# Host-laid vectors, constants and bias; first output weights split a stage earlier; neighbour sums on VectorE

**Profiler page.** One profiled execution on the slowest core, in us unless ns is written; L12 is line 12 of the kernel. 1 busy time (PEld: TensorE's weight loads), 2 busy tenths in 40 slices (PEclk: granted clock), 3 DMA queues, 4 the chain that ended last, 5 costly groups with the idle time before them and its releaser, 6 DMA issues. The chain is left out here.

```text
span 4467.6 us, 108489 instructions
## 1 busy us (share of the span) xinstructions
PE 4079.3 (91%) x47874; PEld 3470.3 (78%) x47874; DVE 2157.8 (48%) x3506; ACT 1387.1 (31%) x2945; POOL 1344.8 (30%) x933
## 2 busy tenths in 40 slices
PE   5999798999999997899948888888868999999999
PEld 5889567888888886788747777777757888888888
DVE  4662462353352442546747777777743253242351
ACT  3331472211111112234435555555532211011111
POOL 3111233211111113422145566566523311111111
PEclk8999899999999998999979999999979999999999
DMA  4222433212213113122232222222143212313213
GB/s 124 70 79 73 119 93 110 69 38 85 85 38 116 55 44 107 60 79 71 94 100 78 67 80 80 67 81 75 51 147 106 91 38 65 104 36 97 74 37 108
DMA packets 399059, 356.42 MB, mean 80 GB/s; under 512 B 62912, under 2 KB 370112, under 8 KB 396544
## 3 DMA queue, kind: packets, MB, share of 16 engines
q1 hardware_dynamic: 389888, 345.60, 25.0%
q10 hardware_dynamic: 8704, 3.88, 0.4%
HBM read 247.16 MB, written 102.24 MB: 78 GB/s over the span
## 5 line engine op out<-in xcount | busy, mean ns | idle before, releaser
L423 POOL TENSOR_TENSOR f_wlow<-f_raw,f_whigh 128x1024 fp32r<-128x1024 f32 (+1 forms) x152 | 359.9, 2368 | 1677.2 <-ACT f_whigh L512 1677.2
L492 PE MATMUL f_ps<-fx_hh,f_whigh 128*128 128x512 f32 (+1 forms) x2112 | 530.4, 359 | 0.0
L492 PE MATMUL f_ps<-fx_hl,f_whigh 128*128 128x512 f32 (+1 forms) x2112 | 529.3, 359 | 0.0
L492 PE MATMUL f_ps<-fx_hh,f_wlow 128*128 128x512 f32 (+1 forms) x2112 | 528.7, 358 | 0.0
L512 ACT ACTIVATE f_whigh<-f_raw 128x1024 fp32r<-128x1024 f32 (+1 forms) x152 | 156.6, 1030 | 891.9 <-PE f_ps L492 864.4
L492 PEld LDWEIGHTS f_ps<-fx_hl,f_whigh 128*128 128x128 f32 x2112 | 349.4, 189 | 65.5
L492 PEld LDWEIGHTS f_ps<-fx_hh,f_whigh 128*128 128x128 f32 x2112 | 349.4, 189 | 65.0
L492 PEld LDWEIGHTS f_ps<-fx_hh,f_wlow 128*128 128x128 f32 x2112 | 349.0, 189 | 65.3
L579 DVE TENSOR_TENSOR f_xo<-f_ps,f_xo 128x512 f32<-128x512 f32 x168 | 90.7, 596 | 625.7 <-PE f_ps L492 593.6
L492 PE MATMUL f_ps<-mo_oh,f_whigh 128*128 128x512 f32 (+1 forms) x1440 | 362.6, 360 | 25.4 <-POOL f_wlow L423 25.4
L492 PE MATMUL f_ps<-mo_ol,f_whigh 128*128 128x512 f32 (+1 forms) x1440 | 360.0, 358 | 0.0
(11 more groups left out here) (291 smaller groups left out, 8496.0 us busy)
## 6 DMA issues: line engine op xcount, KB each, us to landing
f_xo<-xres SPq DMA_DIRECT2D x64, 640.0 KB, 3.9
xres<-f_xo SPq DMA_DIRECT2D x48, 640.0 KB, 2.9
f_raw<-in_ffn_w_gate SPq DMA_DIRECT2D x44, 512.0 KB
f_raw<-in_ffn_w_up SPq DMA_DIRECT2D x44, 512.0 KB
sc_rk<-rkvl SPq DMA_DIRECT2D x80, 256.0 KB
rkvl<-ri_ot SPq DMA_DIRECT2D x28, 640.0 KB
f_raw<-in_ffn_w_down SPq DMA_DIRECT2D x32, 448.0 KB
qkv_raw<-in_na_w_qkv SPq DMA_DIRECT2D x24, 512.0 KB, 5.5
```

The lines of the kernel that those rows point to most:

```text
L423: nc.gpsimd.tensor_tensor(wlow[:, m % 2, 0:kt], raw[:, 0:kt], whigh[:, m % 2, 0:kt].bitcast(F32), ALU.subtract).then_inc(cut_lo, 1)
L492: last = nc.tensor.matmul(ps[:, m % 2, n, 0:count], w[:, m % 2, k], x[:, k, t0:t0 + count], start=(k == 0 and w is whigh and x is xh), sto ...
```

**Starting point.**

| what | before |
|---|---|
| median of the timed runs | 4458.7 us |
| profiled execution: time, span | 4469.37 us, 4467.6 us |
| mean granted TensorE clock | 0.964 of full speed |
| busy share PE, PEld, DVE, ACT, POOL | 91%, 78%, 48%, 31%, 30% |
| ScalarE's cut of a weight tile, GpSimd's difference (means) | 1.03 us, 2.37 us |
| gate: ScalarE's wait for the gate weights | 20.5 us |
| gate: VectorE's wait for ScalarE's split of them | 27.9 us |
| RWKV inputs: VectorE's waits at the blend for GpSimd's sums | 2.9 us in two |

**Computes.**

```python
def _trunk(x, ...):
    for i in range(DEPTH):                       # DEPTH = 2
        hn = _rms(x, norm_mix[i])
        if i % 2 == 0:
            x = x + neighbourhood_attention(hn, na_w_qkv, na_w_o, na_q_gain, na_k_gain, na_rpb)
        else:
            out, v_first = rwkv7_mixer(hn, ...)
            x = x + out
        x = x + conv_ffn(_rms(x, norm_ffn[i]), ffn_w_gate[i], ffn_w_up[i], ffn_conv_w[i], ffn_conv_b[i], ffn_w_down[i])

def neighbourhood_attention(h, w_qkv, w_o, q_gain, k_gain, rpb):
    ...
    sc = jnp.where(mask, q . k + bias(rpb), NEG_INF)     # 8 x 16 window on the token grid
    p = jax.nn.softmax(sc, axis=(-2, -1))
    return (p . v) @ w_o

def rwkv7_mixer(h, ..., mu, w_r, w_k, w_v, w_o, w0, w1, w2, a0, a1, a2, g1, g2, k_k, k_a, r_k, ln_w, ln_b):
    xx = 0.5 * (previous token + next token) - h
    xr, xw, xk, xv, xa, xg = (h + xx * mu[i] for i in range(6))
    r, k, v = xr @ w_r, xk @ w_k, xv @ w_v
    g = sigmoid(xg @ g1) @ g2
    decay, a = ...                               # from tanh(xw @ w1) @ w2 + w0 and (xa @ a1) @ a2 + a0
    y = both directions of the recurrence over tokens, summed
    yn = per-head norm of y * ln_w + ln_b
    return ((yn + bonus) * g) @ w_o
```

**Change tried.** All parameter vectors by channel, the convolution's weights, the query and key gains, the constants of attention, scan and gate, and attention's bias windows are arranged by the host, so that each is read by one load with long rows. The first two weight tiles of each output product are loaded and split in the stage ahead (attention, gate), in buffers that outlive it. In the RWKV inputs the neighbour sums go from GpSimd to VectorE, and the two token ends to ScalarE. In the gate the first `y` tile is loaded in three token groups, and the gate's inputs share memory with the third buffers of `y` and of the bonus.

```diff
-EARLY = 10
+EARLY = 3
...
-                with nc.allow_non_contiguous_dma("gain by channel"):
-                    sp.dma_start(g[:], gain.rearrange("(k p) -> p k", p=P)).then_inc(gain_in, 16)
+                sp.dma_start(g[:], gain).then_inc(gain_in, 16)
...
+class FirstWeights:
+
+
+    def __init__(self, nc, ph, w):
+        self.nc, self.view = nc, w.rearrange("(k p) n -> p k n", p=P)
+        self.raw = ph.sb("raw", [P, KT, P])
+        self.whigh = ph.sb("whigh", [P, 2, KT, P], F32R)
+        self.wlow = ph.sb("wlow", [P, 2, KT, P], F32R)
+        self.w_in, self.cut_hi, self.cut_lo = (nc.alloc_semaphore(f"{ph.name}_{x}") for x in ("w_in", "cut_hi", "cut_lo"))
+
+    def kept(self):
+        return self.raw, self.whigh, self.wlow, self.w_in, self.cut_hi, self.cut_lo
+
+    def load(self, sp, m):
+        if m:
+            sp.wait_ge(self.cut_lo, m)
+        sp.dma_start(self.raw[:], self.view[:, :, m * P:(m + 1) * P]).then_inc(self.w_in, 16)
+
+    def cut(self, act, m):
+        act.wait_ge(self.w_in, 16 * (m + 1))
+        self.nc.scalar.activation(self.whigh[:, m], self.raw[:], ACT.Copy).then_inc(self.cut_hi, 1)
+
+    def low(self, pool, m):
+        pool.wait_ge(self.cut_hi, m + 1)
+        self.nc.gpsimd.tensor_tensor(self.wlow[:, m], self.raw[:], self.whigh[:, m].bitcast(F32), ALU.subtract).then_inc(self.cut_lo, 1)
+
...
-        raw = ph.sb("raw", [P, KT, P])
-        wlow = ph.sb("wlow", [P, 2, KT, P], F32R)
-        whigh = ph.sb("whigh", [P, 2, KT, P], F32R)
+        raw, whigh, wlow, w_in, cut_hi, cut_lo = first
+        ph.own += [w_in, cut_hi, cut_lo]
...
-                load_weights(0)
                 load_x(0)
                 load_x(1)
-                with nc.allow_non_contiguous_dma("gain by channel"):
-                    sp.dma_start(g[:], gain.rearrange("(k p) -> p k", p=P)).then_inc(gain_in, 16)
-                load_weights(1)
+                sp.dma_start(g[:], gain).then_inc(gain_in, 16)
                 sp.dma_start(ident[:], consts["ident"]).then_inc(small_in, 16)
                 sp.dma_start(ones[:], consts["ones"][:, 0:2]).then_inc(small_in, 16)
-                with nc.allow_non_contiguous_dma("convolution weights by channel"):
-                    for c in range(3):
-                        sp.dma_start(cw[:, c], conv_w[c].rearrange("(f p) -> p f", p=P)).then_inc(conv_in, 16)
-                    sp.dma_start(cw[:, 3], conv_b.rearrange("(f p) -> p f", p=P)).then_inc(conv_in, 16)
+                sp.dma_start(cw[:], conv).then_inc(conv_in, 16)
                 q = 0
...
-                low(0)
-                low(1)
...
-                cut(0)
-                cut(1)
...
-                with nc.allow_non_contiguous_dma("gains by channel"):
-                    for half in range(2):
-                        for n, gain in enumerate((q_gain, k_gain)):
-                            sp.dma_start(gains[half * HD:(half + 1) * HD, n:n + 1],
-                                         gain.rearrange("(p a) -> p a", a=1)).then_inc(small_in, 16)
+                sp.dma_start(gains[:], qk_gain).then_inc(small_in, 16)
...
         def load_bias(queue, p, h):
             s = p % 2
-            for r in range(16):
-                dst = rawp[r * TC:(r + 1) * TC, s, h].rearrange("p r b c -> p r (b c)")
-                queue.dma_start(dst, rpb_prompt[2 * p + h, :, 15 - r:31 - r]).then_inc(bias_in[s][h], 16)
-            for r in range(4):
-                src = rpb_sample[2 * p + h, :, 3 - r:7 - r]
-                queue.dma_start(raws[r * SC2:(r + 1) * SC2, s, h], src).then_inc(bias_in[s][h], 16)
+            queue.dma_start(rawp[:, s, h].rearrange("p r b c -> p (r b c)"), rpb_prompt[2 * p + h]).then_inc(bias_in[s][h], 16)
+            queue.dma_start(raws[:, s, h].rearrange("p r c -> p (r c)"), rpb_sample[2 * p + h]).then_inc(bias_in[s][h], 16)
...
                 load_pair(0)
-                load_bias(sp, 0, 0)
                 load_pair(1)
...
+                first.load(sp, 0)
+                first.load(sp, 1)
...
+                first.low(pool, 0)
+                first.low(pool, 1)
...
-                act.dma_start(maskp[:], consts["mask_prompt"]).then_inc(small_in, 16)
-                act.dma_start(masks[:], consts["mask_sample"]).then_inc(small_in, 16)
-                act.dma_start(ident[:], consts["ident"]).then_inc(small_in, 16)
+                act.dma_start(small[:], consts["attention"]).then_inc(small_in, 16)
+                load_bias(act, 0, 0)
                 load_bias(act, 0, 1)
...
+                    if p == PAIRS - 1 and t in (1, 5):
+                        first.cut(act, t // 4)
...
-                for k in range(KT):
-                    pool.wait_ge(normed, k + 1)
-                    for a, b in ((1, T_PROMPT - 1), (T_PROMPT + 1, T - 1)):
-                        nc.gpsimd.tensor_tensor(near[:, k, a:b], x[:, k, a - 1:b - 1], x[:, k, a + 1:b + 1], ALU.add)
-                    nc.gpsimd.tensor_copy(near[:, k, 0:T_PROMPT + 1:T_PROMPT], x[:, k, 1:T_PROMPT + 2:T_PROMPT])
-                    nc.gpsimd.tensor_copy(near[:, k, T_PROMPT - 1:T:T_SAMPLE], x[:, k, T_PROMPT - 2:T - 1:T_SAMPLE]).then_inc(near_done, 1)
...
+                def edges(k):
+                    act.wait_ge(near_sum, k + 1)
+                    nc.scalar.activation(near[:, k, 0:T_PROMPT + 1:T_PROMPT], x[:, k, 1:T_PROMPT + 2:T_PROMPT], ACT.Copy)
+                    nc.scalar.activation(near[:, k, T_PROMPT - 1:T:T_SAMPLE], x[:, k, T_PROMPT - 2:T - 1:T_SAMPLE], ACT.Copy).then_inc(near_done, 1)
...
-                own(0)
-                own(1)
+                for k in range(2):
+                    own(k)
+                    edges(k)
                 for k in range(KT):
                     if k + 2 < KT:
                         own(k + 2)
+                        edges(k + 2)
...
                 def normalise(k):
                     nc.vector.scalar_tensor_tensor(x[:, k], x[:, k], g[:, k:k + 1], rs, ALU.mult, ALU.mult).then_inc(normed, 1)
+                    dve.wait_ge(normed, k + 1)
+                    nc.vector.tensor_tensor(near[:, k, 1:T - 1], x[:, k, 0:T - 2], x[:, k, 2:T], ALU.add).then_inc(near_sum, 1)
...
-                sp.dma_start(wa[:, 0], w2).then_inc(wa_in, 16)
-                sp.dma_start(wa[:, 1], a2).then_inc(wa_in, 16)
+                sp.dma_start(wa[:], w2_a2).then_inc(wa_in, 16)
...
-                loads = [(ident[:], consts["ident"]), (block64[:], consts["block64"]), (keep[:], consts["keep"]),
-                         (m_strict[:], consts["m_strict"]), (m_incl[:], consts["m_incl"]), (eye2[:], consts["eye2"]),
-                         (m_level[:], consts["m_level"])]
-                with nc.allow_non_contiguous_dma("parameters by channel"):
-                    for i, q in enumerate((w0[0], w0[1], a0[0], a0[1], k_a, r_k)):
-                        act.dma_start(prm[:, i], q.rearrange("(k p) -> p k", p=P)).then_inc(small_in, 16)
-                for dst, src in loads:
-                    act.dma_start(dst, src).then_inc(small_in, 16)
-                act.wait_ge(small_in, 16 * 13)
+                act.dma_start(prm[:], prm_in).then_inc(small_in, 16)
+                act.dma_start(small[:], consts["scan"]).then_inc(small_in, 16)
+                act.wait_ge(small_in, 32)
...
+        gl, gr, g2a = yt[:, 2, 0], yt[0:3 * rest, 2, 1], bt[:, 2, 0:D]
...
                 def load(p):
+                    if p == 2:
+                        sp.wait_ge(gate_lo, 4)
                     if p >= 3:
...
-                load(0)
-                sp.dma_start(centre[:], consts["centre"]).then_inc(small_in, 16)
-                sp.dma_start(block64[:], consts["block64"]).then_inc(small_in, 16)
-                sp.dma_start(ident[:], consts["ident"]).then_inc(small_in, 16)
-                with nc.allow_non_contiguous_dma("parameters by channel"):
-                    for i, q in enumerate((ln_w, ln_b)):
-                        sp.dma_start(prm[:, i, :], q.rearrange("(k p) -> p k", p=P)).then_inc(small_in, 16)
+                for g, (t0, n) in enumerate(TOK_GROUPS):
+                    sp.dma_start(yt[:, 0, :, t0:t0 + n], ysc[:, 0, :, t0:t0 + n]).then_inc(y_first[g], 16)
+                    if g == 0:
+                        sp.dma_start(small[:], consts["gate"]).then_inc(small_in, 16)
+                        sp.dma_start(prm[:], prm_in).then_inc(small_in, 16)
+                sp.dma_start(bt[:, 0], bsc[:, 0]).then_inc(b_in[0], 16)
                 for p in range(1, PAIRS):
                     load(p)
+                first.load(sp, 0)
+                first.load(sp, 1)
 
...
+                    if u in (NU - 4, NU - 1):
+                        first.cut(act, int(u == NU - 1))
...
+                    if p == 0:
+                        pool.wait_ge(y_first[g], 16)
+                    elif g == 0:
+                        pool.wait_ge(y_in[p % 3], 16 * (p // 3 + (p % 3 > 0)))
...
+                    if u in (NU - 7, NU - 4):
```

(70 more changed lines are left out.)

90 lines of the change are left out of this document (41 added, 49 removed).

**Outcome.** The edit saved 0.83% of the run time.

The changed kernel takes 4420.0 us (median of four runs, 4413.3 to 4423.3) against 4455.6 us for the kernel before, measured beside it (four runs, 4449.0 to 4463.4): a ratio of 0.9917, 95% interval 0.9896 to 0.9939, so about 36 us less, somewhere between 27 and 46. The profiled execution took 4417.9 us, its span is 4415.9 us, and its mean granted clock 0.970.

The account below looks back on a forecast made before the run. TensorE is fed nearly without a break in long product stages, so only its standstills at stage borders can shrink: 13 + 15 + 6 + 4 + 2 - 3 = 37 us, giving 4422 us, eight times in ten between 4396 and 4443 us.

Parts of the forecast that it names:

- Scan: Scan's start: with two loads, TensorE starts 9 to 10 us after the stage's first issue, in place of 22.7; gain 13 us.
- Output products: Start of both output products: first split's load, ScalarE cut and GpSimd difference leave the path, about 8 us each; gain 15 us.
- Attention: Attention's start: ScalarE issues 18 fewer loads before its first exponential, shortening TensorE's longest wait on att_low, 8.7 us; gain 6 us.
- Gate: Gate's start: a 22.2 us wait ends with the parameters, but ScalarE waits 20.5 us for gate weights beside it; gain 4 us.
- Products of query, key and value: Query and key gains read as one load; gain 2 us.
- RWKV inputs: Before the first low part: three neighbour sums on VectorE, about 4.5 us, against 2.9 us waiting for GpSimd; loss 3 us.
- The rival: Eight added VectorE passes all become TensorE's wait, 12 us, gains vanish behind near-simultaneous waits: 4471 us; chance of slower 0.04.

**Why the prediction was right, and where it was not.**

The forecast was 4422 us, 37 us less than the 4458.7 us before; measured were 4420 us beside 4455.6 us, 36 us less, with an interval of 27 to 46. It summed six terms over the stretches in which TensorE stands still. Five of them held in sign and roughly in size; that the sum came out within 1 us is partly luck, since one term had the wrong sign and the interval is 19 us wide.

The main cause of the gain is that three starts of stages lost work ahead of TensorE's first instruction: the first weight tiles of both output products, the scan's constants and parameters, attention's bias. With these three undone together the changed kernel kept only 11 to 12 us of its gain (ratio 0.9973, 0.9964 to 0.9982, against 0.9917). In the traces they are 16, 9 to 11 and 7 us long, of 43 us of shorter stages in all.

- **Scan, forecast 13 us, measured 11.** It was said that single-word vectors in ScalarE's queue hold the constants up, and that without them the first operands set the start 9 to 10 us after the first issue. Measured were 11.8 us after it, in place of 22.7, and the wait then ended with such an operand, sc_kk; the start had been placed some 2 us too early. With the seven constants as single loads again but the vectors in one, the start came at 13.2 us; with the vectors in single words as well, at 20.9 us. So six vectors in single words cost some 8 us against one load with long rows, and seven loads of constants in place of one about 2. The Trainium skill, "DMA: Bandwidth & Descriptors", section "Rules for kernel authors", says that a last dimension that isn't contiguous becomes one descriptor per element and should be rearranged. The trace agrees: the page of the kernel with the scan's loads undone counts 24,976 packets under 512 bytes, the changed kernel's 18,640, a difference of 6,336, and six vectors of 1,024 elements are 6,144.
- **Output products, forecast 15 us, measured 15.5.** The step was that load, cut and difference leave the path at both products and the end of the stage ahead stays. TensorE's two gaps went from 25.4 to 9.9 us, and to 25.9 us with this part alone undone. Of the first gap's 5.7 us that are left, 4.7 pass before the stage ahead ends with GpSimd's last difference.
- **Attention, forecast 6 us, measured 7.** The size held, the reason only half. It was put down to ScalarE's issues before its first exponential. The trace shows the scores waiting for GpSimd's bias sum, which began 17.0 us after the stage's first issue, once the last of 20 loads had landed, and 9.4 us after it with two loads. With the 20 loads put back the sum began at 17.4 us and the second score came at 21.0 us in place of 13.8. TensorE's first score came 1.4 us later than before (12.0 against 10.6 us after the first issue), where the timeline has the next pair's loads right behind those that it waits for; with these put behind the bias loads again it still came at 11.4 us, so most of this stays open.
- **Gate, forecast 4 us, measured 4.** The wait that ended with the parameters shrank from 22.2 to 16.8 us, but the first output moved only from 34.3 to 30.6 us after the stage's first issue: ScalarE still waits 18.4 us for the gate's weights and splits them first, as the forecast said. No run has this part undone.
- **Products of query, key and value, forecast 2 us, measured 2**: 15.7 to 13.7 us from the first issue to the first product, by the two traces alone.
- **RWKV inputs, forecast a loss of 3 us: wrong in sign.** This is the step that failed. It added three sums of 1.5 us, 4.5 us in all, to VectorE ahead of the first low part and set against them only the 2.9 us that VectorE stood waiting for GpSimd. That alone makes a loss of 1.6 us; the 3 us have no working. And GpSimd's sums also made VectorE's own passes longer: the blend took 3.1 to 3.2 us beside them and 1.5 us without. From the first normalise to the first low part VectorE took 16.3 us with GpSimd's sums, in the kernel before and again when the sums alone went back, and 14.1 us with its own: two shorter blends save 3.1 us, two other shorter passes 0.7, the wait 2.9, against 4.5 added. TensorE's wait for the first low part went from 21.8 to 19.5 us, and it was 20.6 us when the sums went back; the first loop's period was 6.6 us with GpSimd's sums and 6.0 us with VectorE's. The stage became 3 us shorter by the change, and 8 to 10 us longer than in other kernels on the same chip when the sums went back, in one run.

By the traces the terms add up to 43 us (11 + 15.5 + 7 + 4 + 2 + 3), 6 more than forecast, which is the error of the RWKV inputs; the scan's term was 2 us too large and others were as much too small. The interval of the measured gain, 27 to 46 us, holds both sums. The times give less than the traces' lengths both for the whole, 36 against 43 us, and for the three parts undone together, some 25 against 33; this lies within the scatter, and why it is so both times stays open. The rival, that the added passes all become TensorE's wait while the gains vanish behind waits that end at nearly the same moment, did not come: the passes shortened the loop, and a later wait took part of a gain only in the gate, where that had been priced in.

The granted clock, 0.964 before and 0.970 after, is not where the gain lies. TensorE's busy time fell only from 4079.3 to 4071.9 us; the rest of its span, in which it stood still, fell from 388.3 to 344.0 us, 44 us less. The first three matmuls of a product stage took 1.41 to 1.43 us on both sides of the change, behind a gap of 13.3 us as of 5.7 us, with a granted clock of 0.50 (the lower level, 1.2 GHz) over the first 4 us in both kernels; three took 0.75 us later in the stage, at 1.00 (2.4 GHz).

**What to carry to other kernels.**

Read the start of each stage in the timeline from its first issue to the tensor engine's first instruction: nothing is ahead of it to hide behind, so what is loaded and prepared there counts in full, unless another load ends just as late, as in the gate. Lay out vectors in single words first, which hold up every load behind them in the queue (8 us here in the scan, and 2 us for merging loads that already had long rows). When work moves from GpSimd to VectorE, compare the period of the loop and not the added pass (6.6 to 6.0 us here, with a pass more).

**What was not expected of the hardware.**

VectorE and GpSimd stretched each other's instructions here. With GpSimd's sums, VectorE's blend went from 1.55 to 3.17 us; and GpSimd's copies of two elements, 0.18 us when VectorE stood still, took 1.45 to 1.53 us beside it. The instructions that read or write the neighbour sums in the kernel before (ns min/median/max, first and last start in us):

```profile
L1211 POOL COPY ri_near<-mx_x x8: 182/1447/1448, 1779.7 to 1821.8; 128x2 f32<-128x2 f32 x8
L1212 POOL COPY ri_near<-mx_x x8: 182/1526/1529, 1779.9 to 1823.2; 128x2 f32<-128x2 f32 x8
...
L1386 DVE SCALAR_TENSOR_TENSOR ri_mixed<-ri_near,ri_near_scale,ri_mixed x6: 1552/3126/3169, 1780.1 to 1823.5; 128x1280 f32<-128x1280 f32 x6
```

The Trainium skill, "SBUF — State Buffer", section "Who interferes with whom", says that a VectorE instruction with two inputs in SBUF contends with a GpSimd instruction that reads SBUF, and calls this contention an exclusive lock. The trace agrees: a copy of two elements takes about as long as one VectorE pass (1.45 against 1.49 to 1.55 us), and the blend about twice one pass.

Single words also delayed what came behind them in the queue: with the scan's loads undone, a load of 1,024 words took 2.3 to 2.9 us to issue where the timeline shows it by itself, and the load of the identity right behind six of them 3.78 us, against 0.46 us behind a load with long rows.
